# Expert layers regrouped: gate and up on the two column halves, down blocks in pairs, scatter by 64-row tiles

**Trace summary.** The page is one execution under the profiler, slowest core; times in us unless marked ns, Lnnn a source line. Parts: engine busy times, 40 slices in busy tenths (PEclk is TensorE's granted clock), DMA queues, the critical chain, the costliest instruction groups (busy, mean ns, idle before and its releaser), DMA issues.

```text
span 1837.7 us, 20577 instructions
## 1 busy us (share of the span) xinstructions
PE 1715.4 (93%) x8007; PEld 1011.8 (55%) x8007; DVE 738.9 (40%) x1024; ACT 485.0 (26%) x637; POOL 51.0 (3%) x30
## 2 busy tenths in 40 slices
PE   6999999986999999999969999994999999999995
PEld 5888786864344444343438877782535344443352
DVE  5444236545133333241365464547224132333235
ACT  4333335332111111111135353323211111111112
POOL 1000000002000000000022000002000000000000
PEclk9999799997999999999979999996999999999988
DMA  9553323560999999999946565353799999999982
GB/s 374 204 191 129 111 96 133 211 234 28 414 421 408 421 421 400 422 398 423 421 185 252 183 229 183 138 190 130 294 421 405 422 421 404 422 417 402 421 361 92
DMA packets 76660, 543.58 MB, mean 296 GB/s; under 512 B 8625, under 2 KB 9169, under 8 KB 11170
## 3 DMA queue, kind: packets, MB, share of 16 engines
q1 hardware_dynamic: 74610, 530.64, 72.3%
q0 software_dynamic: 1968, 11.82, 1.7%
HBM read 540.33 MB, written 2.10 MB: 295 GB/s over the span
## 4 chain that ended last, share of the span: by engine, by line
PE 90%; DVE 6%; ACT 2%; issue 1%; DMA 1%; POOL 0%; SPq 0%; DVEq 0%; ACTq 0%
PE bank L964 39%; PE bank L612 9%; PE bank L614 9%; PE bank L613 9%; PE bank L955 5%; PE bank L904 4%; PE bank L936 4%; PE bank L956 3%; PE bank L736 2%; PE bank L858 1%; DVE route L1759 1%; PE bank L809 1%; DVE small L1506 1%; DVE X L1530 1%; DMA w_land<-in_ev_w_in 1%
## 5 line engine op out<-in xcount | busy, mean ns | idle before, releaser
L964 PE MATMUL bank<-w_all,xg 128*64 128x512 f32 x2112 | 475.0, 597 | 1.9 <-DVE xg L1862 1.0
L612 PE MATMUL bank<-w_hi,T_hi 128*128 128x512 f32 (+1 forms) x800 | 313.5, 392 | 20.6 <-DVE w_lo L1483 18.1
L614 PE MATMUL bank<-w_hi,T_lo 128*128 128x512 f32 (+1 forms) x800 | 311.6, 390 | 0.0
L613 PE MATMUL bank<-w_lo,T_hi 128*128 128x512 f32 (+1 forms) x800 | 311.6, 390 | 0.0
L1483 DVE TENSOR_TENSOR w_lo<-w_land,w_hi 128x2048 fp32r<-128x2048 f32 (+1 forms) x96 | 214.3, 2240 | 223.3 <-ACT w_hi L1148 223.3
L964 PEld LDWEIGHTS bank<-w_all,xg 128*64 128x64 f32 x2112 | 143.2, 137 | 270.0 <-issue 267.1
L964 PE MATMUL bank<-w_all,hT 128*64 128x512 f32 x1056 | 256.2, 609 | 7.2 <-issue 6.2
L1148 ACT CAST w_hi<-w_land 128x2048 fp32r<-128x2048 f32 (+1 forms) x100 | 184.4, 1854 | 267.3 <-PE bank L614 260.8
L1910 DVE SCALAR_TENSOR_TENSOR X<-bank,weight,X 128x512 f32<-128x512 f32 x264 | 185.2, 743 | 84.7 <-PE bank L956 84.7
L1900 DVE TENSOR_TENSOR y_lo<-bank,y_hi 128x512 fp32r<-128x512 f32 x132 | 91.3, 692 | 292.7 <-ACT y_hi L1339 292.7
L612 PEld LDWEIGHTS bank<-w_hi,T_hi 128*128 128x128 f32 x800 | 153.7, 192 | 51.8 <-issue 19.1
(11 more groups left out here) (245 smaller groups left out, 1142.7 us busy)
## 6 DMA issues: line engine op xcount, KB each, us to landing
w_all<-in_moe_w_gate SPq DMA_DIRECT2D x132, 1024.0 KB, 12.1
w_all<-in_moe_w_up SPq DMA_DIRECT2D x132, 1024.0 KB, 11.9
w_all<-in_moe_w_down SPq DMA_DIRECT2D x132, 1024.0 KB, 13.0
w_land<-in_ev_w_in SPq DMA_DIRECT2D x32, 1024.0 KB, 5.0
w_land<-in_od_w_in SPq DMA_DIRECT2D x32, 1024.0 KB, 4.9
w_land<-in_ev_w_out SPq DMA_DIRECT2D x16, 1024.0 KB, 4.9
w_land<-in_od_w_out SPq DMA_DIRECT2D x16, 1024.0 KB, 4.8
w_land<-in_att_w SPq DMA_DIRECT2D x7, 1024.0 KB, 4.7
```

The source lines that it names most:

```text
L612: pe.matmul(dst, hi_l, hi_r, start=start, stop=False)
L613: pe.matmul(dst, hi_l, lo_r, start=False, stop=False)
L614: return pe.matmul(dst, lo_l, hi_r, start=False, stop=stop)
L964: ins = pe.matmul(dst[r, :], cols(c), w[:, c, :], start=start and c < 2, stop=stop and c >= 2)
```

**Old kernel.**

| what | value |
|---|---|
| time, median of 3 runs | 1839.88 us (1838.47 to 1840.29) |
| the profiled execution's own time | 1839.47 us |
| its span | 1837.7 us |
| TensorE matmul (PE) busy | 1715.4 us, 93% |
| TensorE weight load (PEld) busy | 1011.8 us, 55% |
| VectorE (DVE) busy | 738.9 us, 40% |
| ScalarE (ACT) busy | 485.0 us, 26% |
| gate and up matmuls, L964 from xg | 475.0 us |
| down matmuls, L964 from hT | 256.2 us |
| scatter matmuls, L955 and L956 | 118.1 + 104.3 us |
| chain that ended last | PE 90%, DVE 6%, ACT 2% |
| HBM read | 540.33 MB, of which the expert weights are 396 units of 1 MB |

**Computes.**

```python
def grouped_moe(x, router_w, router_b, w_gate, w_up, w_down):
    ...
    combine = jnp.einsum('tk,tke->te', gate, jax.nn.one_hot(idx, N_EXPERTS, dtype=jnp.float32)).astype(t.dtype)
    y = jnp.zeros_like(t)
    for e in range(N_EXPERTS):
        h = jax.nn.silu(t @ w_gate[e]) * (t @ w_up[e])
        y = y + combine[:, e:e + 1] * (h @ w_down[e])
    return y.reshape(B, S, D)
```

**Modification.** Gate and up of an expert now run together: the same four units of each, alternating, with gate in partitions 0 to 63 of bank 0 and up in 64 to 127. So one copy takes both out, nothing has to be folded, and `turn` transposes them with 64 x 64 matmuls on the two row halves, into banks 6 and 7. Down takes two blocks at once, one in each half of a bank, so there are two casts to y_hi and two y_lo per expert instead of four. The scatter contracts 64 rows: block 2p from row half 0, block 2p+1 from row half 1, into different banks. The order changes too: down of expert e stands behind gate and up of expert e+1; the turn and slots of e+1 come between its two passes; its first scatter waits for the next expert's product (`h_done`), and its second stands behind the first units of the gate and up after that. Gathers now use banks 1 to 3, come ahead of the first scatter of the quad's third expert, and wait for that expert's second y_lo and for `place_r`, which VectorE writes between product and second y_lo. The order of the transfers follows. The overflow rounds are changed likewise. Also, the token counts are copied from bank 3 to `hot` ahead of the ranks.

Most removed lines are left out; they stand in the kernel above.

```diff
...
+                        load(s // 4, s % 4, moe_src(layer, hottest if e == 4 else 4 * q + e, part, j), ring=w_all)
+                    def up_gate(pos, e):
                         for j in range(4):
...
+                            fetch(pos + 2 * j, e, 0, j)
+                            fetch(pos + 2 * j + 1, e, 1, j)
+                    def down(pos, e):
+                        for n in range(4):
+                            fetch(pos + n, e, 2, n)
+                    for e in range(4):
+                        up_gate(12 * e, e)
+                        if e or not first:
+                            down(12 * e + 8, e - 1)
+                    if last and layer:
+                        up_gate(48, 4)
+                        down(56, 3)
+                        down(60, 4)
+                    elif last:
+                        down(48, 3)
...
+            def gather(Q, n):
+                for q in range(8):
+                    if q >= 3:
+                        pe.wait_ge((xg_out_a, xg_out_v)[(q - 3) % 2], 4 * Q + (q - 3) // 2 + 1)
                     for c in range(2):
                         t = 2 * q + c
...
+                        dst = bank[1 + q % 3][:, c * 4 * CAP:c * 4 * CAP + n * CAP].rearrange("p (e s) -> p e s", e=n)
                         for k in range(2):
                             for a in range(TT):
                                 ins = pe.matmul(dst, (x_hi, x_lo)[k][:, a, t * P:(t + 1) * P], place_r[:, a, 0:n, 0, :],
                                                 start=k == 0 and a == 0, stop=k == 1 and a == TT - 1)
                     ins.then_inc(xg_fill, 1)
+            halves = [slice(0, CAP), slice(CAP, 2 * CAP)]
             def experts(layer):
                 U = Units(layer)
                 pe.wait_ge(place_r_ready, NQUAD * layer + 1)
...
+                gather(NQUAD * layer, 4)
                 pe.wait_ge(ident_ready, layer + 1)
                 def body(q, first, last):
                     Q = NQUAD * layer + q
...
+                    def two_units(pos, dst, cols, start, stop):
+                        for h in range(2):
+                            pe.wait_ge(*U.landed(q, pos + h))
+                        for c in range(4):
+                            for h in range(2):
+                                ins = pe.matmul(dst[halves[h], :], cols(c), U.weights(q, pos + h)[:, c, :],
+                                                start=start and c == 0, stop=stop and c == 3)
+                        ins.then_inc(used, 2)
                     def slots(e):
...
+                        ge(pe, gu_out, 4 * Q + e + (0 if first and not e else 1))
                         for a in range(TT):
                             ins = pe.matmul(bank[1][:, a * P:(a + 1) * P], place_r[:, a, e % 4, :, :]
                                             .rearrange("p k s -> p (k s)"), ident_r[:], start=True, stop=True)
                         ins.then_inc(slots_filled, 1)
...
+                    def turn(e):
+                        E = 4 * Q + e
+                        pe.wait_ge(gu_out, E + 1)
+                        ge(pe, acc_done, 8 * (E - 1))
                         for c in range(4):
...
+                            for h in range(2):
+                                ins = pe.matmul(bank[6 + h][:, c * CAP:(c + 1) * CAP], gu_s[halves[h], c * P:(c + 1) * P],
+                                                const[halves[h], halves[h]], start=True, stop=True)
+                        ins.then_inc(turned, 1)
+                    def scatter(e, p):
                         E = 4 * Q + e
...
+                        pe.wait_ge(y_lo_done, 2 * E + p + 1)
+                        ge(pe, acc_done, 8 * E + 4 * p)
                         for a in range(TT):
...
+                            for k in range(2):
+                                for h in range(2):
+                                    ins = pe.matmul(bank[4 + 2 * a + h][:], placeT[halves[h], e % 2, a * P:(a + 1) * P],
+                                                    (y_hi, y_lo)[k][halves[h], p, :], start=k == 0, stop=k == 1)
+                                    if k:
+                                        ins.then_inc(scat_fill, 1)
+                    def up_gate(pos, e, after_first):
+                        ge(pe, gu_out, 4 * Q + e)
                         for j in range(4):
...
+                            if e in (0, 4):
+                                for s in (xg_out_a, xg_out_v):
+                                    pe.wait_ge(s, 4 * (Q + e // 4) + j + 1)
+                            two_units(pos + 2 * j, bank[0],
+                                      lambda c: xg[:, 4 * j + c, e % 4 * CAP:(e % 4 + 1) * CAP], j == 0, j == 3)
+                            if j == 0:
+                                after_first()
+                    def down(pos, e, following):
+                        E = 4 * Q + e
+                        pe.wait_ge(h_done, E + 1)
+                        for p in range(2):
+                            ge(pe, y_lo_done, 2 * E + p - 1)
+                            two_units(pos + 2 * p, bank[2 + p], lambda c: hT[:, c, :], True, True)
+                            if p == 0 and following is not None:
+                                turn(following)
+                                slots(following)
+                    def first_sums(e, following):
+                        if following is not None:
+                            pe.wait_ge(h_done, 4 * Q + following + 1)
+                        pe.wait_ge(slots_out, 4 * Q + e + 1)
+                        scatter(e, 0)
+                    def first_slots():
+                        pe.wait_ge(xg_out_a, 4 * (Q + 1))
+                        pe.wait_ge(xg_out_v, 4 * (Q + 1))
+                        slots(0)
+                    for e in range(4):
+                        if e == 0 and first:
+                            up_gate(0, 0, first_slots)
+                            turn(0)
+                            continue
+                        up_gate(12 * e, e, lambda: None if first and e == 1 else scatter(e - 2, 1))
+                        down(12 * e + 8, e - 1, e)
+                        if e < 3:
+                            first_sums(e - 1, e)
+                    n = 0 if last and not layer else 1 if last else 4
+                    if n:
+                        pe.wait_ge(place_r_ready, Q + 2)
+                        pe.wait_ge(slots_out, 4 * Q + 4)
+                        pe.wait_ge(y_lo_done, 2 * (4 * Q + 2) + 2)
+                        gather(Q + 1, n)
+                    first_sums(2, 3)
+                    if last and layer:
+                        up_gate(48, 4, lambda: scatter(2, 1))
+                        down(56, 3, 4)
+                        first_sums(3, 4)
+                        scatter(3, 1)
+                        down(60, 4, None)
+                        first_sums(4, None)
+                        scatter(4, 1)
+                    elif last:
+                        scatter(2, 1)
+                        down(48, 3, None)
+                        first_sums(3, None)
+                        scatter(3, 1)
...
+                    def up_gate(pos, e):
+                        act.wait_ge(used, U.used(q, pos + 7))
+                        ge(act, turned, 4 * Q + e)
+                        act.copy(gu_s[:], bank[0][:]).then_inc(gu_out, 1)
                     def silu(e):
                         E = 4 * Q + e
...
+                        act.wait_ge(turned, E + 1)
                         ge(act, h_done, E)
...
+                        act.activation(gsil[:], bank[6][:, 0:4 * CAP].rearrange("p (c s) -> p c s", c=4), ACT.Silu) \
                             .then_inc(silu_done, 1)
                     def slots(e):
@@ -1332,35 +1359,35 @@
                         ge(act, scat_fill, 8 * E - 8)
                         act.copy(placeT[:, e % 2, :], bank[1][:, 0:SEQ]).then_inc(slots_out, 1)
...
+                    def y_out(pos, e, p):
+                        act.wait_ge(used, U.used(q, pos + 2 * p + 1))
+                        ge(act, scat_fill, 8 * (4 * Q + e) + 4 * p - 4)
+                        act.copy(y_hi[:, p, :], bank[2 + p][:]).then_inc(y_hi_done, 1)
+                    def down(pos, e, following):
+                        y_out(pos, e, 0)
+                        if following is not None:
+                            silu(following)
+                            slots(following)
+                        y_out(pos, e, 1)
+                    for e in range(4):
+                        if e == 0 and first:
+                            slots(0)
+                            up_gate(0, 0)
+                            silu(0)
+                            continue
+                        up_gate(12 * e, e)
+                        down(12 * e + 8, e - 1, e)
+                    if not last or layer:
+                        tokens_out(Q + 1, 1 if last else 4)
+                    if last and layer:
```

(162 more changed lines are left out.)

243 lines of the change are left out of this document (29 added, 214 removed).

**Effect.** Change in run time: -1.2%.

| | before | after |
|---|---|---|
| time, median of 4 runs | 1839.43 us | 1816.22 us |
| range | 1838.47 to 1840.29 | 1815.14 to 1818.02 |
| span of the profiled execution | 1837.7 us | 1816.2 us |
| TensorE matmul busy | 1715.4 us, 93% | 1616.2 us, 89% |

The ratio is 0.9875, 95% interval 0.9858 to 0.9892: 1.25% faster.

What follows compares the result with a forecast made beforehand. PE was taken to set the end, the weight stream close behind. Net 1.7 us per expert less gather waits gave 10 us in layer 0 (capped) and 20.5 in layer 1, 28 after edge experts: 1812 us, range 1795 to 1836.

Steps and rivals of the forecast that it cites:

- TensorE set the time before: Expert layers, kernel before: PE busy 459.7 of 464 us and 457.1 of 460, sets the end, weight stream close behind.
- Scatter about 2 us less per expert, from overlapping row halves: Scatter on PE: 16 matmuls cost about 4.3 us per expert; on two row halves they overlap, about 2 us less.
- The expected drag by weight loads: Scatter on two row halves: the overlapping matmuls would be held partly by weight loads, leaving about 2 us saved per expert.
- One turn instead of two folds, 1.1 us less: Each expert on PE: two folds of 1.10 us become one turn of about the same length, 1.1 us less.
- The wait for the next product, 1.4 us: First scatter waits for the next expert's product, behind the last y_hi cast: 0.59 + 0.42 us plus signals, about 1.4 exposed.
- Gathers, 2.1 us more than the ordinary wait: Ahead of each of seven gathers PE also waits for two place_r writes and a y_lo, 0.69 us each: 2.1 more.
- Layer 0 capped by the stream at 10 us: Layer 0: PE's sum gives 21 us, but 180 units at 415 GB/s end near 913, PE near 924: 10 granted.
- Layer 1 wins 20.5 us, under its cap: Layer 1: 17 x 1.7 - 4 x 2.1 = 20.5 us, uncapped, as transfers fall off with some 30 us of PE work left.
- The sum, 28 us (1812): Whole kernel: both layers give 30 us, less some for first and last experts: 28 us, time 1812 us.
- its allowance for first and last experts: First and last experts run unhidden, which lowers the summed gain from 30 us to 28.

**Why the time fell by 23 us, and what the prediction had right and wrong.**

The main cause: TensorE set the time of the expert layers before, and it got about 2.1 us less to do per expert (28.25 us to 26.2). The largest part of that is the scatter, which contracts 64 rows on each of two row halves at once. With both halves' matmuls forced onto one row half, and all else kept, the kernel took 1850.8 us instead of 1816.2, which is slower than before the change. The smaller parts (one turn for two folds, down units multiplied two in a row) are read from the timelines; no run takes them back one by one. What held the gain to 23 us is the weight stream: with only half of every down unit transferred the changed kernel took 1790.0 us, while the kernel before barely moved (1838.6 against 1840.7).

- **TensorE set the time before.** Right. Halving a third of the old kernel's weight transfers brought 0.1%.
- **Scatter about 2 us less per expert, from overlapping row halves.** Right, slightly small: 8 matmuls take 1.12 us, where 4 on the full array took about the same; four such groups took 4.4 us per expert, and two take 2.2. The expected drag by weight loads did not show: on one row half the eight took 1.98 us, so that the overlap is worth a factor of 1.8. The Trainium skill, TensorEngine Tiling (Array Packing), Key Properties, says that different tiles can load weights and multiply in parallel; the trace agrees.
- **One turn instead of two folds, 1.1 us less.** Right: 1.11 us for the turn, 1.10 for each fold. Down passes, not in the sum, gave 0.3 us more, 3.6 us for two units in a row instead of 1.87 each.
- **The wait for the next product, 1.4 us.** Right: at most 1.33 us, 24 times and 30.5 us in all, from ScalarE's 0.59 us cast and VectorE's 0.43 us product behind the last down pass.
- **Gathers, 2.1 us more than the ordinary wait.** As for the wait itself right, a little large: 2.5 to 3.3 us, seven times and 21.7 us in all, where 1.4 + 2.1 us each would be 24.5. An after-effect on the clock was not foreseen: inside the gathers behind layer 0's three waits the granted clock is 0.57 to 0.61 over four us.
- **Layer 0 capped by the stream at 10 us.** Right in size, 10.7 us, and in part by luck. The cap took the stream's 415 GB/s as fixed and all 10 us from TensorE's work behind the stream's end. But the stream went to 421, and its last unit landed 458.4 us after the layer's first expert matmul instead of 461.9, which is 3.5 us; from there to the end of the last scatter it took 14.5 us instead of 21.7, which is the other 7.2.
- **Layer 1 wins 20.5 us, under its cap.** Wrong, and the step that failed: it won 9.3. The cap was read from the end of the stream, where transfers fall off some 30 us before TensorE is done, as if that distance could be won. Most of it stands after the change as well: from the landing of the last weight unit to the end of the last scatter it took 27.6 us before (1790.8 to 1818.4) and 25.8 after (1769.6 to 1795.4). Fewer units were left to multiply (6 instead of about 10), but the new order has 6.7 us of waits there instead of 2.8. So that part gave 1.8 us, and the stream had to give the rest. It already ran at 415 of the 421 GB/s that it reaches, for 192 units, which is worth 6.9 us; its last unit landed 487.3 us after the layer's first expert matmul instead of 494.9, 7.6 us sooner. TensorE waits 14.9 us for weights in layer 1, and with half of every down unit transferred layer 1 ran 14.1 us shorter, 499.0 us instead of 513.1. That is 23.4 us less than before the change, and layer 0 then ran 25.5 us less, so that TensorE's side of the sum (20.5 and 21 us) was near, and it was the cap that was mis-sized.
- **The sum, 28 us (1812), against 23.** The miss of 11 us in layer 1 was partly made up by 4.8 us between the layers, which the prediction did not have, and by its allowance for first and last experts; to that extent 1812 came near 1816 by luck. Of the 4.8 us some is run-to-run scatter: the stretch took 353.8 to 355.9 us in five runs with edits of the changed kernel, 352.9 in the change itself, and 357.6 in both traces of the old order. What shortens it was not tested.

The proof that the new hand-off is hidden rather than harmless: a second buffer for hT removed all its 30.5 us of waits, and the time stayed within noise (1814.3), since waits for weights rose from 27 to 65 us. With a shorter stream the same buffer brought 52 us.

On the stream's limit: the changed kernel's rows show 421 GB/s at a DMA share of 1.01 in each 100 us stretch from 480 to 880 us, and over 1300 to 1740. The Trainium skill, HBM Reference, Specifications (TRN2), gives about 425 GB/s for a core that streams alone, bounded by its 16 DMA engines. The trace agrees, with 421.

**What to carry to other kernels.**

Where TensorE sets the time but the stream beside it runs at 415 of its best 421 GB/s, the most that a faster TensorE can bring is what the stream can still give and what its own work behind the last landing loses, and both are to be worked out layer by layer. The distance between the last landing and the last matmul is not slack as it stands: of 27.6 us layer 1 won 1.8, and of 21.7 layer 0 won 7.2. Where the same matmuls can be put on two row halves of 64 instead of one, they overlap: eight took 1.12 us instead of 1.98. Waits that such a reorder adds should be tested with the limiter taken away, as they show their price only then.

**What the runs showed of the hardware that was not expected.**

Matmuls on different row halves did not start in the order of the program. With four matmuls of row half 0 put ahead of four of row half 1, y_hi and y_lo by turns, the trace has two y_hi starting within 15 ns of each other, then two y_lo, and so on, and the eight took 1.14 us, where the alternating order took 1.12; forced onto one half they took 1.98 us, 0.23 us from start to start. No record names a matmul's row half, so that the pairs are one of each half is inferred from these spacings, and no run excludes that the order was changed on the way from the program to the chip. The Trainium skill, TensorE: Matmul & The Clock Gate, The mechanism, says that matmuls start and end strictly in program order; here the starts in the trace differ from the kernel's order, and the measurement decides. The ends are modelled and tell nothing.

A wait ahead of a gather can also cost clock. Ahead of six gathers in the middle of the two layers TensorE waits 3.1 to 3.3 us in the changed kernel. Behind the three in layer 0 the granted clock over four us is 0.60, 0.57 and 0.61, so that part of them ran at 1.2 GHz instead of 2.4; behind the three in layer 1 it is 1.00. What makes the difference was not traced. The four us behind the first such wait of each layer:

```profile
553.00:557.00 4.00, 4.00 (x23) 4.00 (x23) 0.69 (x1) 1.08 (x2) 0.00 (x0) 0.60 1.02 422
1378.00:1382.00 4.00, 4.00 (x35) 4.00 (x35) 1.39 (x2) 1.17 (x2) 0.00 (x0) 1.00 1.01 420
```

The clock is also where the 10 us lie that two hT buffers and halved down transfers together brought beyond the waits that the buffers removed. Here are the two layers from the first expert matmul to the last scatter's end, first with halved transfers alone, then with both edits:

```profile
455.97:914.11 458.14, 427.06 (x2273) 176.76 (x2272) 127.15 (x203) 52.60 (x96) 3.38 (x3) 0.98 0.91 362
1268.40:1767.39 498.99, 465.41 (x2467) 198.71 (x2466) 139.51 (x240) 53.22 (x103) 1.11 (x2) 0.97 0.84 337
456.93:889.72 432.79, 421.74 (x2273) 172.39 (x2272) 128.27 (x204) 53.37 (x96) 4.27 (x3) 0.99 0.94 383
1245.19:1717.20 472.01, 459.47 (x2467) 192.75 (x2466) 139.84 (x240) 53.23 (x103) 1.12 (x2) 0.98 0.88 356
```

TensorE sits idle 41.1 us less in the second pair. It is also busy 11.3 us less, for the same number of matmuls, at a granted clock that is 0.01 higher in both layers. Together that is the 52 us.
